# Expert blocks of a hybrid encoder layer: the gated rows turned by VectorE instead of TensorE

## The diff under test

VectorE turns the gated product of a block in 16 transposes of 32 partitions x 64 into a buffer of which there are now two; TensorE's two transposes and ScalarE's copy remain only for the blocks before 3. ScalarE moves all 16 pieces of the gathered rows, and VectorE turns them in two wide transposes, the second from a new buffer. TensorE's eight gate and up products run without the break after four. POOL issues the store of block b-2 at the start of its step, not at the end.

```diff
-        hTb = xdt[:, 0:2 * P].rearrange("p (k t) -> p k t", k=2)
-        moved = [zz[:, 0:DE], zz[:, DE:2 * DE], btok[:, :]]
+        hTb = [xdt[:, u * 2 * P:(u + 1) * 2 * P].rearrange("p (k t) -> p k t", k=2) for u in range(2)]
+        moved = [zz[:, 0:DE], zz[:, DE:2 * DE], rows_34[:, 0:DE], rows_34[:, DE:2 * DE]]
...
-            V.transpose(hT[b % 2][:, :, 64:96], btok[:, :].rearrange("p (c i) -> p c i", i=32)).then_inc(s["pieces_read"], 1)
-            for q in range(4):
-                ins = V.transpose(hT[b % 2][32 * q:32 * (q + 1), :, 96:128], quarter(b, 3, q))
-            ins.then_inc(s["rows_turned"], 1)
+            V.transpose(hT[b % 2][:, :, 64:128].rearrange("p c (g t) -> p g c t", g=2),
+                        rows_34.rearrange("p (g c i) -> p g c i", g=2, i=32)).then_inc(s["rows_turned"], 1)
...
-            after(nc.vector, s["hbT_full"], b - 1)
+            after(nc.vector, s["hbT_out"], b - 1)
             V.tensor_tensor(hb2[u], silu_g[u], PB[u][:, DE:], ALU.mult).then_inc(s["hb_ready"], 1)
+
+        def turn_hidden(b):
+
+            u = b % 2
+            nc.vector.wait_ge(s["hb_ready"], b + 1)
+            nc.vector.wait_ge(s["dn_full"], b - 1)
+            by_block = hb2[u].rearrange("p (k q i) -> p k q i", k=2, i=32)
+            for g in range(4):
+                for q in range(4):
+                    ins = V.transpose(hTb[u][32 * q:32 * (q + 1), :, 32 * g:32 * (g + 1)], by_block[32 * g:32 * (g + 1), :, q, :])
+            ins.then_inc(s["hbT_out"], 1)
...
             def step(b):   # POOL
                 if b < EARLY:
                     return
+                if b - 2 >= EARLY:
+                    pool.wait_ge(s["fin_out"], b - 1 - EARLY)
+                    store(b - 2)
                 keep(b - 1)
                 residual(b + 1)
                 gather(b + AHEAD)
                 if b - 1 >= EARLY:
                     pool.wait_ge(s["fin_sq"], b - EARLY)
                     root_of((b - 1) % 2, b - EARLY)
-                if b - 2 >= EARLY:
-                    pool.wait_ge(s["fin_out"], b - 1 - EARLY)
-                    store(b - 2)
...
-                pe_gate_up(pe, b, weights, 0, 4)
-                pe.wait_ge(s["hb_ready"], b)
-                pe_hidden(pe, b - 1)
-                pe_gate_up(pe, b, weights, 4, KD)
+                if b - 1 < EARLY:
+                    pe.wait_ge(s["hb_ready"], b)
+                    pe_hidden(pe, b - 1)
+                pe_gate_up(pe, b, weights, 0, KD)
                 pe.wait_ge(s["hbT_out"], b)
                 pe_down(pe, b - 1, slot)
...
                 if n0 == 0:
                     act.wait_ge(gathered[b % GB], 16 * (b // GB + 1))
-                    after(act, s["pieces_read"], b - EARLY)
+                    after(act, s["rows_turned"], b - EARLY)
                 for n in range(n0, n1):
                     g, q = n // 4, n % 4
                     ins = nc.scalar.activation(moved[g][32 * q:32 * (q + 1), :], quarter(b, g, q), ACT.Copy)
-                if n1 == 12:
+                if n1 == 16:
                     ins.then_inc(s["rows_moved"], 1)
...
                 silu(b)   # ScalarE
-                move(b + 2, 6, 12)
-                hidden(b)
+                move(b + 2, 8, 16)
                 if b - 1 >= EARLY:
                     squares((b - 1) % 2, 2 * b, h2[:, :])
-                move(b + 3, 0, 6)
+                move(b + 3, 0, 8)
...
                 gate(b)   # VectorE
+                turn_hidden(b)
                 weigh_block(b - 1)
                 turn(b + 2)
```

More of the change, by code:

```diff
@@ L273, in build @@
             smp_masks smp_dec_full smp_dec_out smp_new
-            tab_cols tab_rows rows_ready lists_out tables gx_T gx_out early_ready rows_moved pieces_read rows_turned gu_full silu_out hb_ready hbT_full hbT_out
+            tab_cols tab_rows rows_ready lists_out tables gx_T gx_out early_ready rows_moved rows_turned gu_full silu_out hb_ready hbT_full hbT_out
             dn_full dn_out idx_out fin_mean fin_sq fin_r fin_out all_stored""".split()
@@ L333, in build @@
         xr_buf = [xT_mem[0][:, 0:D], xT_mem[1][:, 0:D]]
+        rows_34 = take(2 * DE)
         def half(b):
@@ L1766, in pe_down @@
                 for k in range(2):
-                    mm = nc.tensor.matmul(dn_bank[b % 2][n], hTb[:, k, :],
+                    mm = nc.tensor.matmul(dn_bank[b % 2][n], hTb[b % 2][:, k, :],
                                           arena[:, bass.ds(slot + KD * 2 * DE + k * D + n * 512, 512)], start=k == 0, stop=k == 1)
@@ L1813, in pe_phase2 @@
             used = over_pairs(pe, step)
-            pe.wait_ge(s["hb_ready"], 2 * used)
-            pe_hidden(pe, 2 * SURE - 1)
             slot = pe.value_load(final_slot, min_val=0, max_val=SLOT_AT[2])
@@ L1841, in hidden @@
                 act.wait_ge(s["hbT_full"], b + 1)
-                after(act, s["dn_full"], b)
-                nc.scalar.activation(hTb, YBv, ACT.Copy).then_inc(s["hbT_out"], 1)
+                after(act, s["dn_full"], b - 1)
+                nc.scalar.activation(hTb[b % 2], YBv, ACT.Copy).then_inc(s["hbT_out"], 1)
             def squares(u, halves, out):
@@ L1862, in act_phase2 @@
             silu(2)
-            move(3, 0, 12)
+            move(3, 0, 16)
             hidden(1)
-            move(4, 0, 12)
+            move(4, 0, 16)
             hidden(2)
-            move(5, 0, 6)
+            move(5, 0, 8)
             act.wait_ge(s["tables"], 1)
@@ L1881, in step @@
                     V.tensor_copy(final_w, wt[:, b:b + 1])
-                    V.tensor_copy(final_slot, tab[0:1, TAB_SLOT, b:b + 1])
+                if b % 2 == 0 and b // 2 >= SURE - 1:
+                    V.tensor_copy(final_slot, tab[0:1, TAB_SLOT, b + 1:b + 2])
                 if b < EARLY:
```

## What the kernel has to compute

```python
def run_block(args):
    toks, e = args
    xb = h_pad[toks]
    return (jax.nn.silu(xb @ w_gate[e]) * (xb @ w_up[e])) @ w_down[e]

ys = lax.map(run_block, (slot_tok.reshape(n_blocks, MOE_BLOCK), block_e))
ys = ys.reshape(n_slots, -1) * slot_w[:, None]
out = jnp.zeros((T + 1, ys.shape[1])).at[slot_tok].add(ys)[:T]
...
y = rms_norm(x + out, final_norm_g)
```

## Baseline

| what | us |
|---|---|
| median of 3 runs (2746.0 to 2749.86) | 2748.12 |
| profiled execution, its own time | 2747.71 |
| its span | 2745.9 |
| TensorE busy in the span | 2708.2 |
| VectorE busy | 1832.3 |
| ScalarE busy | 1444.3 |
| one step of the loop on TensorE (eight matmul passes of line 1750 at 2302.82, again at 2313.34) | 10.52 |
| of it: start to start of eight passes with the two transposes of line 1759 between (2302.82 to 2306.47) | 3.65 |
| of it: start to start without them (2306.47 to 2309.91) | 3.44 |

### Profiler output for the unedited kernel

One profiled execution on the slowest core, in us unless ns is written; L12 is line 12 of the kernel. 1 busy time (PEld: TensorE's weight loads), 2 busy tenths in 40 slices (PEclk: granted clock), 3 DMA queues, 4 the chain that ended last, 5 costly groups with the idle time before them and its releaser, 6 DMA issues.

```text
span 2745.9 us, 37936 instructions
## 1 busy us (share of the span) xinstructions
PE 2708.2 (99%) x11641; PEld 1755.7 (64%) x11641; DVE 1832.3 (67%) x5081; ACT 1444.3 (53%) x3339; POOL 741.6 (27%) x1278
## 2 busy tenths in 40 slices
PE   8999999999999999999999999999999999999997
PEld 6777677767776777677767777774444444444443
DVE  5777777677777776777777677775555555555554
ACT  2455545454445444544455455544666666666665
POOL 1021112111121112111211121122454545555555
PEclk9999999999999999999999999999999999999999
DMA  8212111221112111211121112146987777767754
GB/s 325 95 62 76 64 47 47 70 70 47 47 53 87 47 47 48 85 53 47 47 77 62 47 47 76 50 170 256 351 292 255 244 241 271 269 233 273 244 193 139
DMA packets 97582, 360.55 MB, mean 131 GB/s; under 512 B 29873, under 2 KB 31538, under 8 KB 87378
## 3 DMA queue, kind: packets, MB, share of 16 engines
q1 hardware_dynamic: 48850, 236.13, 24.1%
q0 software_dynamic: 48528, 121.90, 13.6%
HBM read 284.20 MB, written 121.46 MB: 148 GB/s over the span
## 4 chain that ended last, share of the span: by engine, by line
PE 95%; DMA 2%; DVE 2%; issue 1%; POOL 0%; SPq 0%; ACT 0%; POOLq 0%; DVEq 0%
PE PB L372 24%; PE PB L1750 20%; PE PB L383 17%; PE PB L460 12%; PE TB L1767 5%; PE SS L1767 5%; PE YB L460 4%; PE YB L414 2%; DMA arena<-in_w_in 1%; PE SS L423 1%; PE SS L427 1%; PE TB L436 1%; PE YB L1759 1%; PE MB L405 1%; DVE xc L835 0%
## 5 line engine op out<-in xcount | busy, mean ns | idle before, releaser
L372 PE MATMUL PB<-arena,hT 128*128 128x512 f32 (+2 forms) x2112 | 727.0, 498 | 3.2 <-DVE arena L1183 1.7
L1750 PE MATMUL PB<-arena,hT 128*128 (+1 forms) x1280 | 575.1, 592 | 0.0
L372 PEld LDWEIGHTS PB<-arena,hT 128*128 128x128 f32 x2112 | 396.9, 191 | 271.4 <-issue 222.7
L383 PE MATMUL PB<-hT,arena 128*128 128x128 f32 x4224 | 487.0, 276 | 5.0 <-DVE arena L1171 5.0
L383 PEld LDWEIGHTS PB<-hT,arena 128*128 128x128 f32 x4224 | 481.5, 193 | 8.9 <-issue 5.3
L1750 PEld LDWEIGHTS PB<-arena,hT 128*128 128x128 f32 x1280 | 237.0, 190 | 268.3 <-issue 268.3
L460 PE MATMUL PB<-arena,tT 128*128 128x274 f32 (+1 forms) x1056 | 358.0, 493 | 0.3 <-ACT tT L646 0.3
L1208 POOL TENSOR_SCALAR rs<-sq 128x2 f32<-128x2 f32 (+1 forms) x66 | 12.6, 191 | 1206.9 <-ACT h L762 887.5
L460 PEld LDWEIGHTS PB<-arena,tT 128*128 128x128 f32 x1056 | 195.4, 190 | 139.9 <-issue 120.6
L835 DVE SCALAR_TENSOR_TENSOR xc<-xT,cols,xc 128x128 f32<-128x128 f32 x792 | 216.8, 346 | 3.5
L762 ACT ACTIVATE h<-x_res 128x1024 f32<-128x1024 f32 x33 | 34.9, 1056 | 297.6 <-DVE x_res L955 297.6
(11 more groups left out here) (293 smaller groups left out, 4032.8 us busy)
## 6 DMA issues: line engine op xcount, KB each, us to landing
arena<-in_w_expert SPq DMA_DIRECT2D x32, 2048.0 KB
arena<-in_w_expert SPq DMA_DIRECT2D x32, 1024.0 KB
h_rows<-h SPq DMA_DIRECT2D x34, 512.0 KB, 6.0
x_in<-in_x_rows SPq DMA_DIRECT2D x33, 512.0 KB, 4.3
hT<-in_x_cols SPq DMA_DIRECT2D x33, 512.0 KB, 3.6
x_res<-in_x_rows SPq DMA_DIRECT2D x33, 512.0 KB, 3.5
dec<-running_sums SPq DMA_DIRECT2D x33, 512.0 KB, 3.7
x_rows<-x_res SPq DMA_DIRECT2D x33, 512.0 KB, 5.3
```

The costliest lines, as they stand in the source:

```text
L372: mm = nc.tensor.matmul(out, hT[u][:, k, :], w_group(name)[:, k, :], start=k == 0, stop=k == KD - 1)
L383: mm = nc.tensor.matmul(PB[b][:, c * P:(c + 1) * P], w_block(name, c)[:, k, :], hT[u][:, k, :], start=k == 0, stop=k == KD - 1)
L1750: mm = nc.tensor.matmul(PB[u][:, :], hT[u][:, k, :], arena[:, bass.ds(slot + k * 2 * DE, 2 * DE)], start=k == 0, stop=k == KD - 1)
```

## On the chip

Change in run time: +1.6%.

| what | before, us | after, us |
|---|---|---|
| median | 2747.86 (6 runs) | 2791.82 (6 runs) |
| ratio to before | | 1.0157, 95% interval 1.0146 to 1.0168 |
| span of the profiled execution | 2745.9 | 2790.1 |

The change costs 44 us. The page of the changed kernel says where to look: first its busy time and the chain of waits that ended last (shares of the span by engine), then groups of instructions (shapes and count, busy us, mean ns of one, idle before them and what ended it).

What follows compares the result with a forecast made beforehand. It took the VectorE-ScalarE ring, not TensorE, to set the step: 10.93 us against 10.52, 0.41 us times 77 steps is 31.6 us, plus about 2 us at the end: 2781 us, range 2766 to 2795.

Steps and rivals of the forecast that it cites:

- the removal from TensorE is a true saving: Expert loop: two transposes leaving a gapless TensorE save 0.21 us, so it could run at about 10.3 us a step.
- the ring would set the step: Expert loop: the lengthened VectorE-ScalarE ring, not TensorE, sets the step, 10.93 us against 10.52.
- The price of the small transposes: VectorE in the ring: 238 ns each at 64 columns, extrapolated from 305 at 128 and 439 at 256; 16 take 3.8 us.
- the gap between them: VectorE's 16 small transposes: 12 ns between them, as in existing groups of four, making 4.0 us instead of 3.8.
- the deduction for overlap: VectorE-ScalarE ring: a little overlap between long operations, taken off a sum of 10.9 to 11.0 us.
- The ring's terms: Silu to gate 0.42, gate 0.42, weighing 1.41, turn 2 x 0.70, eight moves 3.37: 7.0 us; small transposes 4.0.
- The end: Behind the loop: the longer way from the last gate to the end adds about 2 us.
- POOL's new order: POOL's step: later keep and gather have several us of slack, so nothing was counted for them.
- The way to the other side: VectorE's 16 transposes overlap, under 0.2 us each; ring below 10.3 us, TensorE paces, about 2733 us; faster given 0.09.

## Afterwards

### Why the prediction was right, and where it was off

**The main cause** of the 44 us is a ring of waits between VectorE and ScalarE that the change made longer than TensorE's work: silu, gate, 16 small transposes, weighing of the block before, turn of the gathered rows, eight moves into the buffers that the turn has just read, next silu. It takes 11.0 us a step against 10.52 before, and 76 steps of 0.48 us are 36.7 of the 44.2 us between the profiled executions; the rest lies before and behind the loop. The cause is shown, not only argued: with the transposes merely put behind the turn, out of the ring, with no work taken away, the step fell to 10.36 us and the kernel took 2744.07 us against 2791.82.

**That the removal from TensorE is a true saving** (0.21 us a step) was right. With ScalarE moving 12 pieces again and VectorE turning the last four itself, and TensorE still without its transposes, the ring fell to 9.9 us, TensorE paced at 10.30 us a step, and the kernel took 2735.67 us against 2748.52 before. In the changed kernel the ring hid this saving.

**That the ring would set the step** was right. Neither part does so alone: the 16 small transposes with the old 12 pieces gave 10.30 us a step, all 16 pieces with the gated rows still turned by TensorE 10.52 us (2751.91 us in all). Together they pass what TensorE needs. Busy time would have told the opposite: with 12 moves VectorE was busy 9.59 us of a step, with 16 moves 7.99 us, and the former is the faster kernel.

**The price of the small transposes**, extrapolated from 305 ns at 128 columns and 439 at 256 to 238 ns at 64, was right: 236 ns. So was the gap between them; 16 took 3.98 us against 4.0. The Trainium skill, "VectorE: DVE Perf Modes", section "The TRN2 errata", says that operations from SBUF pay a fixed cost per instruction, so that many small tiles pay it each time; the trace agrees, with 236 ns at 64 columns against 439 at 256, under twice the time for four times the columns.

**The term that was mis-sized** is the deduction for overlap. The ring's terms were 7.0 and 4.0 us, and some 0.09 us was taken off for overlap between long operations. The overlap came: the weighing took 1.33 us of the ring and not 1.41, the turn 1.29 and not 1.40. But the handovers that were not counted (0.04 us before the transposes, 0.03 behind them, 0.10 from the turn to the moves) and the moves (3.40 against 3.37) took it back: 11.01 us, not 10.93. Over 76 steps that is 6 us. The way into the loop was left out: moving all 16 pieces of the first blocks cost 3.1 us once, and with the old pieces it was 0.2 us. The end took 3.2 us more and not 2, and about 2.0 of it is POOL's new order, which was put at nothing.

**That POOL's new order counts for nothing** was right in the loop and missed about 2 us behind it: with the store alone put back to the end of POOL's step the kernel took 2787.77 us, with the same 11.01 us a step and 2.0 us less after the last silu.

**The way to the other side** (transposes in a row overlap and take under 0.2 us each) did not come: their starts lie 0.25 us apart.

TensorE's wait in the changed kernel, 0.45 us a step on the small transposes, is the trap of this profile. It suggests that they must end sooner after their silu. The kernel with the transposes behind the turn, in which they ended 10 us after their silu instead of 5, was 48 us faster.

### What to carry to other kernels

Before work is moved to an engine with idle time, look for the rings of waits that it joins: follow one engine's in-order list to the buffer that it waits for, to who gives that back, and round to the start; the sum of a ring that closes once a step, not the busy share of any member, is the shortest step. If the work must go there, put it behind the operation that gives buffers back or feeds the other engine; its place in the order was worth 48 us here, with the amount of work unchanged. Then sum the ring that it joins at its new place: here that one, between TensorE and VectorE, came to 10.35 us, the whole step, and left no slack. A wait of the former bottleneck on the new work can name the last link and not the cause, as it did here.

### What the runs showed of the hardware

The small transposes do not overlap: 16 of 32x64 took 3.98 us, a start every 0.25 us at 236 ns each, while a wide one of 128x512 was followed after 0.62 us at 702 ns. It does not take 32 partitions for that: in the kernel before, one of 128x256 took 0.40 us and the next started 0.43 us after its start. The Trainium skill, "Perfetto Trace Analysis", section "Optimizing Scalar/DVE Operations", says that a VectorE operation in SBUF holds the engine some 60 ns for data access, and that the profile shows about twice that, as the half in which the write is acknowledged overlaps the next instruction. The wide transpose comes near, with some 80 ns of it under the next; for the small ones the measurement differs, and it decides: the next starts only after the profiled time of the one before.
